# First chunk of an expert loop moved between one-hot groups, gathers one chunk later, and a final norm spread over the end

## The chip, the cores and the metric

One NeuronCore of a Trainium2 chip runs the whole program. The number that counts is the device time of one execution in microseconds. Five engines work side by side, each with its own instruction order: TensorE (PE, with its weight loads PEld), VectorE (DVE), ScalarE (ACT), GpSimd (POOL) and SyncE (SP). They wait for each other on semaphores. DMA transfers are issued by SP, ACT and POOL, and 16 DMA engines carry them.

## What is computed

The program is one inference step of an encoder layer on 640 tokens (512 of a new stream, 128 of running streams) of width 2048: a mixer (convolution and gated delta rule), then an expert retrieval, then a final RMS norm. Only the retrieval and the final norm are touched here:

```python
idx = ...      # per token 8 heads x 16 experts of 16384, by product keys
gate = softmax(s_fin)
hid = einsum('pd,phkd->phk', xb, u[idx])
act = gelu(hid) * gate
x = x + einsum('phk,phkd->pd', act, v[idx])
y = rms_norm(x, norm_final_g)
```

The tables `u` and `v` (called the first and the second table below) have 16384 rows of 2048 f32 each.

## The kernel before, in words

The mixer and the key search take the first 2739 us. Then a second block of code begins, and the change lies in it alone. It treats the 640 tokens in two ways at once. For 384 tokens (three "dense" tiles of 128) the whole tables are multiplied on PE, and a gate matrix that is zero where an expert was not chosen masks the result. For the other 256 tokens (two "gather" tiles) only the chosen rows are fetched from DRAM by POOL's indirect DMAs, and DVE does the arithmetic.

**One-hot stage.** The gate matrix `gates_dram` (128 x 128 experts x 384 tokens) is built in 48 groups of 8 tokens. Per group DVE writes two one-hot tiles (L1754, L1755) and scales half of one (L1758), ACT scales the other half (`weigh`, L1694), PE multiplies them (8 matmuls, L1637), and ACT copies the result from `ps` into a staging tile (L1705). There are two one-hot buffers and two staging tiles. Six groups fill a stage of 48 tokens; SP then writes it (3 MB, in runs of 192 bytes, L1595). A staging tile is used again only when its write has landed, so ACT waits at a stage's start for the write of two stages earlier. At the end DVE waits for all eight writes, since the staging tiles lie where the accumulator `accT` will be, and clears it (L1761).

**Expert loop.** The 128 blocks of 128 experts go in 32 chunks of 4. In a chunk there are 8 steps `j`. A step has one unit of the first table: SP loads 512 KB (L1605), ACT rounds it into `whi` (L1713), DVE forms the rest `wlo` (L1775), PE does 24 matmuls in three products (L1653, L1654, L1657). Two units make one tile of hidden values; ACT applies gelu (L1719), SP loads the gate rows (L1609), and DVE multiplies them into `aT` (L1781). The second table follows one chunk behind: ACT issues the load of 512 KB (L1727), PE does 16 matmul instructions (L1669), DVE adds two results to `accT` (L1788). Beside it each step has a gather of one row per token of the first table and one of the second (1 MB each, L1861), a dot product on DVE (L1808) and a scaled addition (L1818).

The order is written out by hand in `phases`: chunk 0 with the first table alone, 31 full chunks in two loops, and a last one with the second table alone. The waits are counts on semaphores; `wait_count` is such a wait plus an increment of a pacing semaphore.

**Final norm.** When all is added, SP loads the gain and the residual rows of the dense tiles (4 MB, L1613, L1614), PE transposes `accT` (L1680), and DVE, tile by tile, adds (L1845), sums the squares (L1830), takes the reciprocal of ACT's square root and scales (L1837). SP writes each tile out (L1618).

## Times and profile before

| | us |
|---|---|
| median of 3 runs (range) | 5391.13 (5389.76 to 5395.6) |
| the profiled execution | 5387.43, its span 5385.6 |
| PE busy | 5092.4 (95%) |
| DVE busy | 3040.9 (56%) |
| ACT, POOL busy | 816.0, 931.5 |
| start of the second block | 2739.2 |
| last gate matrix group copied | 2906.3 |
| first matmul of the second table | 2975.9 |
| last matmul of the second table | 5335.6 |

The page's lines on the 40 slices of the span, to be read as busy tenths of each slice (a slice is 134.6 us); the last line is what the DMAs moved:

```profile
PE   7999998999999899989945999999999999999996
PEld 5555555877777577987745777777777777777774
DVE  1465653333332111026886777777777777777776
...
PEclk8999999999999999999988999999999999999998
DMA  2111111111120223221169988998899988899995
GB/s 104 66 56 66 63 45 51 55 52 62 52 79 34 93 101 133 79 102 56 53 102 200 384 344 340 352 350 346 339 350 355 351 350 345 340 352 349 346 350 220
```

The one-hot stage lies in slices 21 and 22, the expert loop in slices 22 to 40, the final norm in the last. A group of matmuls is named by its line; "idle before" is the time for which its engine had nothing to do ahead of these instructions, followed by what ended the wait.

### The profile page before, as it was taken

What the parts mean: (1) busy time and instruction counts of PE and PEld (TensorE: products, weight loads), DVE (VectorE), ACT (ScalarE), POOL (GpSimd) and SP (SyncE); (2) the same over time, 40 slices, a digit from 0 to 9 for tenths busy, and PEclk for the clock granted to TensorE, in tenths of its full rate; (3) what the DMA queues carried; (4) which work ended last, traced back from release to release, by engine and by line L of the source; (5) the groups of instructions that cost most, each with busy time, mean ns of one, the idle gap of its engine ahead of it and who ended that gap; (6) DMA issues with size and microseconds to landing.
All of it is one profiled execution on the core that took longest, in us unless ns stands there. A gap on an engine that the chain in (4) does not pass through costs nothing. (4 is left out here: it accounts for less than half of the span.)

```text
span 5385.6 us, 70851 instructions
## 1 busy us (share of the span) xinstructions
PE 5092.4 (95%) x23085; PEld 3817.4 (71%) x23085; DVE 3040.9 (56%) x3960; ACT 816.0 (15%) x1196; POOL 931.5 (17%) x760
## 2 busy tenths in 40 slices
PE   7999998999999899989945999999999999999996
PEld 5555555877777577987745777777777777777774
DVE  1465653333332111026886777777777777777776
ACT  1111111111111000121144111111111111111110
POOL 0000000000000000310000333233332333333330
PEclk8999999999999999999988999999999999999998
DMA  2111111111120223221169988998899988899995
GB/s 104 66 56 66 63 45 51 55 52 62 52 79 34 93 101 133 79 102 56 53 102 200 384 344 340 352 350 346 339 350 355 351 350 345 340 352 349 346 350 220
DMA packets 331074, 1059.35 MB, mean 197 GB/s; under 512 B 153744, under 2 KB 170512, under 8 KB 245264
## 3 DMA queue, kind: packets, MB, share of 16 engines
q0 software_dynamic: 74752, 538.99, 25.9%
q1 hardware_dynamic: 219280, 383.99, 21.5%
q10 hardware_dynamic: 36864, 134.23, 6.6%
q8 instruction: 82, 1.34, 0.1%
q14 instruction: 96, 0.79, 0.0%
HBM read 1002.74 MB, written 54.39 MB: 196 GB/s over the span
## 5 line engine op out<-in xcount | busy, mean ns | idle before, releaser
L1669 PE MATMUL ps<-aT,work 128*128 128x384 f32 x4096 | 1366.5, 487 | 9.3 <-DMA work<-in_v_units 5.3
L1669 PEld LDWEIGHTS ps<-aT,work 128*128 128x128 f32 x4096 | 772.5, 190 | 492.5 <-issue 20.5
L1653 PE MATMUL ps<-xhi,whi 128*128 128x384 f32 x2048 | 758.5, 370 | 26.6 <-ACT whi L1713 26.6
L1654 PE MATMUL ps<-xlo,whi 128*128 128x384 f32 x2048 | 685.6, 335 | 0.0
L365 PE MATMUL ps<-arena 128*128 128x512 f32 x1280 | 657.6, 596 | 7.7 <-DVEq L775 7.7
L1861 POOL DMA_INDIRECT work<-in_peer_u,cur_u x256 | 435.9, 1703 | 1185.4 <-DVE hid L1808 1178.3
L1818 DVE SCALAR_TENSOR_TENSOR keep<-work,act_w,keep 128x2048 f32<-128x2048 f32 x256 | 600.8, 2347 | 12.8 <-DMA work<-in_peer_v,cur_v 11.5
L1808 DVE CUSTOM_DVE_ANT_0 work<-work,keep 128x2048 f32<-128x2048 f32 x256 | 584.9, 2285 | 24.0 <-DMA work<-in_peer_u,cur_u 23.2
L1713 ACT ACTIVATE whi<-work 128x1024 fp32r<-128x1024 f32 x256 | 270.8, 1058 | 2033.8 <-PE ps L1657 1968.4
L411 PE MATMUL ps<-arena 128*128 128x320 f32 x1920 | 535.0, 433 | 2.1 <-issue 1.6
L1775 DVE TENSOR_TENSOR wlo<-work,whi 128x1024 fp32r<-128x1024 f32 x256 | 313.0, 1223 | 374.9 <-ACT whi L1713 331.3
L366 PEld LDWEIGHTS ps<-arena 128*128 128x128 f32 x1280 | 243.9, 191 | 307.3 <-issue 307.3
L411 PEld LDWEIGHTS ps<-arena 128*128 128x128 f32 x1920 | 357.0, 190 | 140.3 <-issue 5.2
L1653 PEld LDWEIGHTS ps<-xhi,whi 128*128 128x128 f32 x2048 | 385.7, 188 | 59.8 <-issue 27.1
L1654 PEld LDWEIGHTS ps<-xlo,whi 128*128 128x128 f32 x2048 | 385.8, 188 | 32.7
L1657 PE MATMUL ps<-xhi,wlo 128*128 128x384 f32 x2048 | 396.2, 334 | 0.8 <-DVE wlo L1775 0.8
L1788 DVE TENSOR_TENSOR work<-work,ps 128x384 f32<-128x384 f32 x512 | 271.3, 550 | 220.2 <-PE ps L1669 204.2
L1861 POOL DMA_INDIRECT work<-in_peer_v,cur_v x256 | 307.1, 1199 | 392.3 <-DVE keep L1818 346.4
L1657 PEld LDWEIGHTS ps<-xhi,wlo 128*128 128x128 f32 x2048 | 358.6, 188 | 1.0 <-issue 1.0
L1184 PE MATMUL ps<-keep 128*128 128x320 f32 x1024 | 278.1, 435 | 24.7 <-PEq L1033 24.7
L826 DVE SCALAR_TENSOR_TENSOR arena<-arena,par 128x880 f32<-128x880 f32 x232 | 263.4, 1135 | 56.2 <-DVE arena L826 54.1
L1271 PE MATMUL ps<-d_x,keep 128*128 128x320 f32 x1024 | 280.0, 434 | 3.9 <-DVE d_x L1376 3.9
(284 smaller groups left out, 4840.8 us busy)
## 6 DMA issues: line engine op xcount, KB each, us to landing
work<-in_u_units SPq DMA_DIRECT2D x256, 512.0 KB
work<-in_v_units ACTq DMA_DIRECT2D x256, 512.0 KB
keep<-in_w_units SPq DMA_DIRECT2D x58, 1024.0 KB, 4.8
arena<-in_w_group SPq DMA_DIRECT2D x40, 1024.0 KB, 4.8
arena<-in_w_units SPq DMA_DIRECT2D x30, 1024.0 KB, 4.9
gates_dram<-work SPq DMA_DIRECT2D x8, 3072.0 KB, 21.7
gbuf<-gates_dram SPq DMA_DIRECT2D x128, 192.0 KB
keep<-gates_T SPq DMA_DIRECT2D x32, 320.0 KB, 3.2
```

Source lines behind the costliest of these rows:

```text
L365: pe.matmul(out[:, 0:NP_TOK], w[:, k, :], src[:, k, 0:NP_TOK], start=k == 0, stop=k == n - 1)
L411: m = pe.matmul(ps[0][:, half * 512:half * 512 + HT], homes[r][:, k, :], xnT[:, k, half * HT:half * HT + HT], start=k == 0, stop=k == KD - 1)
L1184: m = pe.matmul(ps[2 * r + j][:, o:o + c.stop - c.start], w3[:, 8 * j + k, :], x[:, k, c], start=k == 0, stop=k == 7)
L1271: m = pe.matmul(ps[r][:, o:o + c.stop - c.start], w3[:, k, :], x2[:, k, c], start=k == 0, stop=k == KD - 1)
L1653: pe.matmul(out, h3[:, k, :], xhi[:, 8 * half + k, :], start=half == 0 and k == 0, stop=False)
L1654: pe.matmul(out, h3[:, k, :], xlo[:, 8 * half + k, :], start=False, stop=False)
L1657: mmi = pe.matmul(out, l3[:, k, :], xhi[:, 8 * half + k, :], start=False, stop=half == 1 and k == 7)
L1669: mmi = pe.matmul(out, w4[:, q, e, :], aT[:, (1 - par) * ET + e, :], start=e == 0, stop=e == ET - 1)
L1775: v.tensor_tensor(wlo[:, r, :], uraw[r], whi[:, r, :].bitcast(F32), ALU.subtract).then_inc(lo_done, 1)
L1808: v.tensor_tensor_reduce(out=urow[j % 2], in0=urow[j % 2], in1=xg[:, ut, :], scale=1.0, scalar=0.0, op0=ALU.mult, op1=ALU.add, accum_out=h ...
L1818: v.scalar_tensor_tensor(x1g[:, vt, :], vrow[j % 2], act_w2[:, j:j + 1], x1g[:, vt, :], ALU.mult, ALU.add).then_inc(v_used, 1)
L1861: pool.indirect_dma_start(out=dst, out_offset=None, in_=table, in_offset=bass.IndirectOffsetOnAxis(ap=cur, axis=0)).then_inc(ld, 16)
```

## The change

Three things are edited.

1. **First chunk.** The first table's units of chunk 0 no longer have a phase of their own. Each of the 8 units stands behind three one-hot groups on PE, and its `wlo` behind the first of the three on DVE. The remaining 24 groups follow. Its units are loaded into four buffers `pre` in the place where the gather tiles' rows will lie; the staging tiles and one-hot tiles are moved to other places of `work`. The gate of chunk 0 is not loaded block by block: DVE multiplies the stages 4 to 7 straight from the staging tiles (`times_stage`), and the stages 0 to 3 from one load of 4 x 192 columns (`g0_ld`). The accumulator is no longer cleared: chunk 1 copies instead of adding.
2. **Gathers.** The first-table gathers of a step now stand in chunks 1 to 32 and those of the second table in chunks 2 to 33, each one chunk later than before. Chunk 33 has second-table gathers alone.
3. **Final norm.** The loads of the residual rows and the gain start when the last unit of the first table is done, into the place of the tokens' split values. DVE's additions and scalings of the dense tiles stand between the eight gather additions of chunk 33. The sums of squares are ACT's (`Square` with `accum_out`), which also takes the square root with scale and bias.

```diff
-        stage = [wk(0, NK, GTOK), wk(NK * GTOK, NK, GTOK)]
-        OH = 2 * NK * GTOK
-        oneh = [[wk(OH + (2 * i + q) * GB * NK, GB, NK) for q in range(2)] for i in range(2)]
+        stage = [wk(0, NK, GTOK), wk(ROWS + D, NK, GTOK)]
+        oneh = [[wk(RAW + (2 * (1 - i) + q) * GB * NK, GB, NK) for q in range(2)] for i in range(2)]
...
         def phases(eng, phase):
-            phase(0, 0, 0, 0, True, False)
...
+            phase(1, 1, 0, None, True)
+            with eng.Fori(0, HALF // 2 - 1) as i:
+                phase(i * 2 + 2, 0, 0, 0, True)
+                phase(i * 2 + 3, 1, 0, 0, True)
...
+            phase(LAST, 1, 1, 1, True)
+            phase(CHUNKS, 0, 1, 1, False)
...
         def _(sp):
+            for m in range(PRE):
+                pre_load(m)
...
             for n in range(NGG):
+                for m in ((4 + 2 * n, 5 + 2 * n) if n < 2 else range(NU, NU + PRE) if n == HALVES else ()):
+                    pre_next(m)
                 sp.wait_ge(g_evac, (n + 1) * NBB + 2)
+                if n == HALVES:
+                    sp.wait_ge(g_out[0], 16 * (HALVES // 2))
                 sp.dma_start(gates_dram.rearrange("i j t -> j i t")[:, :, n * GTOK:(n + 1) * GTOK], stage[n % 2]).then_inc(g_out[n % 2], 16)
+                if n == HALVES:
+                    sp.wait_ge(g_out[1], 16 * (HALVES // 2))
+                    sp.dma_start(gbuf[:].rearrange("p a t -> p (a t)").rearrange("p (e t) -> p e t", e=ET),
+                                 gates_dram[0:ET, :, 0:HALVES * GTOK].rearrange("e j t -> j e t")).then_inc(g0_ld, 16)
...
+                if is_first(c):
+                    pre_next(NU + 4)
+                    pre_next(NU + 5)
+                    for n in range(2):
+                        sp.wait_ge(g_out[n], 16 * (NGG // 2))
+                    for e in range(ET):
+                        sp.wait_ge(a_done, ET + e + 1)
+                        gate_load(ET + e, e % 2)
+                        if e < 2:
+                            pre_next(NU + 6 + e)
+                    sp.wait_ge(lo_done, 2 * NU + 2)
+                    sp.dma_start(rows2[:, 0:GT * D], x1_spill[:, DT * D:]).then_inc(x1g_ld, 16)
...
         def _(pe):
+            with pe.Fori(0, NU // 4) as i:
+                for u in range(4):
+                    for g in range(3):
+                        group(i * 12 + (u * 3 + g), (u * 3 + g) % 2)
+                    first_table(i * 4 + u, u % 2, i * 2 + u // 2, u // 2)
...
         def _(act):
                     if q + 1 < NQ:
                         weigh(q + 1)
...
                     act.activation(stage[n % 2][:, :, b * GB:(b + 1) * GB],
                                    ps[2 + q % 2][:].rearrange("p (b i) -> p i b", b=GB), ACT.Copy).then_inc(g_evac, 1)
+                    unit = q // 3 - 1
+                    if q % 3 == 0 and 0 <= unit < NU:
+                        if unit + 2 < NU:
+                            high_pre(unit + 2)
+                        if unit % 2:
+                            e = unit // 2
+                            act.wait_ge(unit_free, 2 * e + 4)
+                            act.activation(aT[:, e, :], ps[0][:, e % 2 * 512:e % 2 * 512 + TD], ACT.Gelu_apprx_tanh).then_inc(gelu_done, 1)
...
+            for i in range(TILES):
+                act.wait_ge(f_ready, i + 1)
+                act.activation(fin_junk, fin_rows(FIN_ORDER[i]), ACT.Square, accum_out=fin_small[:, 0, i:i + 1]).then_inc(f_sq, 1)
...
         def _(v):
+            gather_coef(LASTV)
+            gather_add(LASTV, 0, 1)
+            v.wait_ge(f_ld, 32)
+            dense(0)
+            gather_add(LASTV, 1, 1)
+            dense(1)
+            result(0)
...
```

In the instruction order, three places matter. The first is SP at the start of the second block. Before, two loads (L1590, L1591), the eight gate writes (L1595) and then chunk 0's units (L1605) and gate rows (L1609):

```order
L1590 DMA keep<-x_spill 128x4096
L1591 DMA keep<-xg_spill 128x4096
L1595 DMA gates_dram<-work 128x128x48 x8
L1605 DMA work<-in_u_units 128x1024 x2
L1609 DMA gbuf<-gates_dram 128x384
```
After, L1606 is a unit of the first table, L1619 the rows of the gather tiles, L1627 a gate write, L1630 the load for chunk 0's gates and L1615 a gate row block of chunk 1:

```order
L1606 DMA keep<-in_u_units 128x1024 x4
L1619 DMA keep<-xg_spill 128x4096
L1606 DMA keep<-in_u_units 128x1024 x2
L1627 DMA gates_dram<-work 128x128x48
L1606 DMA keep<-in_u_units 128x1024 x2
L1627 DMA gates_dram<-work 128x128x48 x3
L1606 DMA keep<-in_u_units 128x1024 x4
L1627 DMA gates_dram<-work 128x128x48
L1630 DMA gbuf<-gates_dram 128x4x192
L1627 DMA gates_dram<-work 128x128x48 x3
L1606 DMA keep<-in_u_units 128x1024 x2
L1615 DMA gbuf<-gates_dram 128x384
```
Fourteen unit loads are in these rows now, on the same queue as the writes, four of them between the fourth and the fifth write.

The second place is DVE in the one-hot stage. Before, the loop body holds a group's three operations (with L1754, L1755, L1758):

```order
L1754 ISA
L1754 TENSOR_TENSOR work<-iota_k,work 128x1024
L1755 ISA
L1755 TENSOR_TENSOR work<-iota_k,work 128x1024
L1758 ISA
L1758 TENSOR_TENSOR work<-work 128x512
L1544 REGISTER_ALU
```
After, L1853, L1854 and L1857 are those three, and L1862 is `wlo` of a unit:

```order
L1853 TENSOR_TENSOR work<-iota_k,work 128x1024
L1854 ISA
L1854 TENSOR_TENSOR work<-iota_k,work 128x1024
L1857 ISA
L1857 TENSOR_TENSOR work<-work 128x512
L1545 ISA
L1862 TENSOR_TENSOR wlo<-keep,whi 128x1024
```
One `wlo` comes to stand behind every third group.

The third place is DVE at the end. Before, behind the last scaled addition (L1818) and the last two additions to `accT` (L1788), the final norm of the first tile (L1830, L1835, L1837) and of the next:

```order
L1818 SCALAR_TENSOR_TENSOR keep<-work,act_w,keep 128x2048
L1788 TENSOR_TENSOR work<-work,ps 128x384 x2
L1830 ISA work,fin_small<-keep 128x2048
L1830 ISA fin_small 128x1
L1835 RECIPROCAL fin_small<-fin_small 128x1
L1837 SCALAR_TENSOR_TENSOR keep<-keep,fin_small,work 128x2048
L1830 ISA work,fin_small<-keep 128x2048
```
After, L1931 is the scaled addition of a gathered row, L1980 the addition of a dense tile, L1971 and L1973 the reciprocal and the scaling:

```order
L1918 TENSOR_TENSOR work<-work,ps 128x384 x2
L1924 TENSOR_TENSOR act_w<-act_w,sel 128x8
L1931 SCALAR_TENSOR_TENSOR keep<-work,act_w,keep 128x2048
L1980 TENSOR_TENSOR keep<-keep,ps 128x1024 x2
L1931 SCALAR_TENSOR_TENSOR keep<-work,act_w,keep 128x2048
L1980 TENSOR_TENSOR keep<-keep,ps 128x1024 x2
L1971 RECIPROCAL fin_small<-fin_small 128x1
L1973 SCALAR_TENSOR_TENSOR keep<-keep,fin_small 128x2048
L1931 SCALAR_TENSOR_TENSOR keep<-work,act_w,keep 128x2048
```
The sums of squares are gone from DVE, and the final norm of dense tiles stands between gather additions that in the order before came ahead of it.

## Rows read from the trace of the kernel before

**Rows 1.** Busy time by stage; columns: engines' busy us, PEclk, DMA share, GB/s.
```profile
2931.00:2976.00 45.00, 39.70 (x217) 38.86 (x217) 30.78 (x28) 12.55 (x15) 12.09 (x11) 0.96 0.89 343
...
2976.00:3050.00 74.00, 74.00 (x309) 56.36 (x310) 57.27 (x57) 10.29 (x14) 26.00 (x22) 0.98 1.00 401
...
3125.00:5284.00 2159.00, 2156.89 (x9248) 1663.27 (x9247) 1602.85 (x1534) 289.49 (x373) 747.35 (x576) 1.00 0.90 347
...
5284.00:5325.00 41.00, 37.52 (x117) 21.48 (x115) 21.76 (x24) 0.92 (x3) 6.79 (x8) 1.00 0.66 234
```

**Rows 2.** Chain that ended last: start us, us, what; expert loop.
```profile
2975.94 6.83 PE ps L1669 x16
...
4154.46 5.16 PE ps L1669 x16
...
4163.78 5.16 PE ps L1669 x16
```

**Rows 3.** Timeline of ACT in the one-hot stage: start us, us, instruction [idle before].
```profile
2764.74 1.02 ACT L1705 ACTIVATE work<-ps 128x1024 f32<-128x1024 f32 x1
...
2770.49 1.02 ACT L1705 ACTIVATE work<-ps 128x1024 f32<-128x1024 f32 x1
...
2807.04 1.28 ACT L1694 ACTIVATE work<-work 128x128 f32<-128x128 f32 x4 [6.80 <-DMA gates_dram<-work]
...
2888.57 1.28 ACT L1694 ACTIVATE work<-work 128x128 f32<-128x128 f32 x4 [6.77 <-DMA gates_dram<-work]
...
2905.24 1.02 ACT L1705 ACTIVATE work<-ps 128x1024 f32<-128x1024 f32 x1 [1.85 <-PE ps L1637]
```

**Rows 4.** The eight gate writes: time to landing, and two 5 us windows.
```profile
DMA to landing us min/median/max: 18.2/21.7/29.2
...
2775.00:2780.00 5.00, 3.30 (x28) 2.98 (x27) 5.00 (x6) 4.33 (x10) 0.00 (x0) 1.00 0.94 187
...
2795.00:2800.00 5.00, 3.33 (x28) 2.98 (x26) 5.00 (x6) 4.37 (x10) 0.00 (x0) 1.00 1.54 145
```

**Rows 5.** Timeline of PE: one one-hot group, two unit starts.
```profile
2759.81 2.02 PE L1637 MATMUL ps<-work 128*128 128x128 f32 x16 [0.85 <-DVE work L1758]
...
2937.05 0.33 PE L1653 MATMUL ps<-xhi,whi 128*128 128x384 f32 x1
...
2941.21 0.33 PE L1653 MATMUL ps<-xhi,whi 128*128 128x384 f32 x1
```

**Rows 6.** Groups of instructions from 2700 us on: count, busy us, mean ns, idle before.
```profile
L1818 DVE SCALAR_TENSOR_TENSOR keep<-work,act_w,keep 128x2048 f32<-128x2048 f32 x256 | 600.8, 2347 | 12.8 <-DMA work<-in_peer_v,cur_v 11.5 <-DVE act_w L1800 0.4
...
L1808 DVE CUSTOM_DVE_ANT_0 work<-work,keep 128x2048 f32<-128x2048 f32 x256 | 584.9, 2285 | 24.0 <-DMA work<-in_peer_u,cur_u 23.2 <-issue 0.6
...
L1775 DVE TENSOR_TENSOR wlo<-work,whi 128x1024 fp32r<-128x1024 f32 x256 | 313.0, 1223 | 374.9 <-ACT whi L1713 331.3 <-issue 43.4 <-DVE work L1761 0.2
...
L1788 DVE TENSOR_TENSOR work<-work,ps 128x384 f32<-128x384 f32 x512 | 271.3, 550 | 220.2 <-PE ps L1669 204.2 <-DVE work L1788 15.4
...
L1713 ACT ACTIVATE whi<-work 128x1024 fp32r<-128x1024 f32 x256 | 270.8, 1058 | 2033.8 <-PE ps L1657 1968.4 <-DMA work<-in_u_units 48.9 <-issue 16.5
...
L1845 DVE TENSOR_TENSOR work<-work,ps 128x1024 f32<-128x1024 f32 x6 | 7.0, 1213 | 0.0
```

**Rows 7.** Timeline of PE at the end of the loop.
```profile
5284.63 20.80 PE L1669 MATMUL ps<-aT,work 128*128 128x384 f32 x64
...
5336.56 3.71 PE L1680 MATMUL ps<-cst,work 128*128 128x128 f32 x32 [0.96 <-DVEq L1826]
```

**Rows 8.** Timeline of POOL and DVE at the end.
```profile
5294.84 0.94 POOL L1861 DMA_INDIRECT work<-in_peer_v,cur_v  x1 [9.03 <-DVE keep L1818]
...
5301.35 2.35 DVE L1818 SCALAR_TENSOR_TENSOR keep<-work,act_w,keep 128x2048 f32<-128x2048 f32 x1 [0.26 <-DMA work<-in_peer_v,cur_v]
...
5348.63 2.29 DVE L1830 CUSTOM_DVE_ANT_0 work<-keep 128x2048 f32<-128x2048 f32 x1 [12.21 <-DMA work<-x_spill]
...
5378.96 2.35 DVE L1837 SCALAR_TENSOR_TENSOR work<-work,fin_small 128x2048 f32<-128x2048 f32 x1
```

## Prediction before the change was run

> **What bounds the kernel now.** I read the table of stages first. From 2931 us on PE is nearly always busy: 2156.89 of the 2159 us from 3125 to 5284, at a granted clock of 1.00, which is 2.4 GHz [rows 1]. The chain that ended last says the same: it is PE alone, and its second-table groups stand 9.32 us apart (4154.46 to 4163.78) [rows 2]. DMA runs at 0.90 and 347 GB/s there, so it is close behind [rows 1]. The change takes no matmul out of this loop, so a gain can only come from its two ends.
>
> *The start.* In the timeline of ACT a one-hot group takes 2.87 us (2764.74 to 2770.49 for two). Two stages begin late, for a gate write: 6.80 us idle at 2807.04, 6.77 us at 2888.57. The last group is copied at 2905.24 + 1.02 = 2906.3 [rows 3]. The second table's first matmul follows at 2975.94 [rows 2]. These 69.7 us hold the landing of the last write, the clearing of `accT`, and eight units of the first table at 4.16 us of PE (2937.05 to 2941.21) [rows 5].
>
> *The end.* Behind the loop's last full step come 64 second-table instructions from 5284.63, a step being 16 in 5.2 us (20.80/4), so the last phase begins at 5289.8. The transposes start at 5336.56 [rows 7]. DVE waits 12.21 us for the residual rows until 5348.63 and starts its last scaling at 5378.96, which takes 2.35 us, to 5381.3 [rows 8]; the output's write takes the remaining 4.3 us to the span's end at 5385.6. From 5289.8 on that is 95.8 us.
>
> **The change, part by part.**
>
> *First chunk among the groups.* On PE three groups (2.02 us each) and a unit are 10.2 us [rows 5]; on DVE three groups and `wlo` (1.22) 9.8 us [rows 3, 6]. Neither sets the pace, since there are only two one-hot buffers. When a unit ends, PE does group 3u+3 (2.0). ACT copies it (1.02), rounds a unit (1.06), does gelu for every second unit (384 columns, at the rate of those 1.06 us for 1024 some 0.4, so 0.2 a unit), and only then scales the row of group 3u+5 (1.28), so PE can start that group some 3.6 us after group 3u+3 [rows 3, 6]. The cycle is 4.16 + 2.0 + 3.6 + 2.0 = 11.8 us against 8.6 for three groups alone: a unit costs 3.2 us, not 4.2, and not nothing. Group 23 would be copied at 2764.74 + 18 x 2.87 + 1.0 = 2817.4 without a stall; seven units ahead of it add 22.4: 2840.
>
> *The writes.* In the trace a write takes 18.2 to 29.2 us to land. It goes in two speeds, 187 GB/s at share 0.94 and 145 GB/s at share 1.54 [rows 4]: 3.146 MB take 16.8 or 21.7 us. With a stage 22 us long in the first half no write stops ACT. In the second half a stage is again 17.2 us, shorter than the writes. On SP's queue write 3 (issued at 2840, landed 2858) is followed by four unit loads (2.1 MB, 5.2 us at 401 GB/s [rows 1]), then write 4 (18.2: 2882), then the load for chunk 0's gates (2 us), then write 5 (the slow kind, 22 to 24: 2908). Stage 7 may start when write 5 has landed, and lasts from 2888.57 to 2906.3 in the trace, 17.7 us [rows 3]: ACT is done at 2925.7. PE's last group is 1.0 earlier, and unit 8 needs 4.2 more: the second table starts at 2929. Without that queue the half would take 24 x 2.87 = 69 plus some 5 us of added DVE work (three quarter-width products, `wlo`, a product of 768 columns) less the same 1.0 and plus the 4.2: 2917. Both ends stay in the range; I take 2928, since stages 3 and 7 of the trace waited just so.
> The Trainium skill, "DMA: Bandwidth & Descriptors", section "Queues, rings and completion order", says that each engine takes the descriptors of one ring in order. Without this rule the unit loads would run beside write 4 and the start would be nearer to 2922; the trace agrees with the rule so far as a write issued behind another shows the longest landing, 29.2 us.
>
> *Chunk 1.* Its gate rows and its units 12 to 15 come behind write 7, which is issued at 2926 behind write 6 and lands near 2950. DVE wants the gate at step 2 (2947) and stalls till about 2953, but PE needs what lies behind it only at step 3 (2956): I count 2 us. No second-table gathers run in this chunk (8 MB less), which covers the write. The copy instead of the addition, the indices, and the order in the loop bodies change nothing on PE: from 2975.94 to 5289.8 are 2313.9 us, and they remain. The last phase begins at 2928 + 2314 + 2 = 5244.
>
> *Last phase with both gathers.* A step now has on DVE 2.29 + 0.08 + 2 x 0.55 + 2.35 = 5.8 us [rows 6], on PE 5.2. It moves 2 x 1.05 MB of rows and 0.52 MB of table. With two buffers of each kind filled at the start, 6 steps x 2.62 = 15.7 MB are left, 2.1 MB for the two first rows of the next chunk, and 4.2 MB of gain and residual rows: 22 MB. The highest rate of a stage is 401 GB/s [rows 1]: 55 us. Bounds: 46 us if DVE sets the pace, 63 if all 25.2 MB count. I take 54, for before 46.8 (5289.8 to 5336.56).
> The fit of the Trainium skill in the section "Anatomy of one DMA — SWDGE (gpsimd) path" of the same page is 2.0 us plus bytes at 436 GB/s: 52.5 us, an estimate. No stage of the trace reaches that rate.
>
> *Last gathers and norm.* From 5348.63 to 5378.96 DVE did 5 dot products (2.29), 6 dense additions (1.21) and 4 scalings (2.35), 28.1 us [rows 6, 8]; 2.2 are left for five reciprocals with their waits on ACT, 0.44 each. Now 8 gather additions x 2.35, 6 dense ones x 1.21 and 5 scalings x 2.79 are 18.8 + 7.3 + 14.0 = 40.1 us. A gather takes 6.5 us from issue to use (5294.84 to 5301.35, where DVE waited for it) [rows 8], and gathers 5 and 7 have only one scaling and one addition, 5 us, ahead of them: 1.5 us each. The squares are ACT's: 2048 columns at twice 1.06 us [rows 6] lie under DVE's work, that of the last tile under the scaling before it. Sum 43 (39 to 48), plus the output 4.3. The 12.21 us of waiting for the rows are gone, and five dot products too, but eight gathers with their additions have moved behind the loop. Together the end is 54 + 43 + 4.3 = 101.3 instead of 95.8: it loses 5.5 us.
>
> *Sum.* The end of the span is 5244 + 101.3 = 5345.3, 40.3 below 5385.6: 47.9 won up to the second table's start, less 2 in chunk 1 and 5.5 at the end. The profiled execution (5387.4) lies 3.7 below the median of the runs shown (5391.1); I subtract 40.3 from the median: 5351.
>
> **The rivals.**
> *A, the forecast:* the start gains some 46, the end loses a few: 5351 (5339 to 5363). Chance 0.46.
> *B, the end is cheap too:* the loads spread well, the last phase is DVE's 46 us, the tail 39, the start at 2917: 11 + 8 + 4 + 2 = 25 us better, 5326. For it: DMA had room in the first chunk alone (343 GB/s, share 0.89) [rows 1]. Against: there DVE waited for gathers. Chance 0.18.
> *C, the queue hits PE:* write 7 is waited for by unit 12 and the gate rows, PE stands still 10 to 15 us in chunk 1, and in the last phase 63 us are needed: 12 + 9 more, 5372. For it: all of SP's loads stand behind the writes. Against: unit 12 is wanted 28 us after the start. Chance 0.21.
> *D, the overlap doesn't come:* the units stand beside the groups in the code, but each hand-over makes PE wait, so a unit costs its whole 4.2 and 2 us of turn-round, 3 us more each: 24 more, 5375. For it: in the trace ACT is busy 2.3 of 2.87 us already, so it has little room. Chance 0.1.
> *E, slower:* PE's granted clock in the loop. It is 1.00 over 2159 us [rows 1]; PE is now without the pauses before the loop. Each per cent less costs 23 us over 2314 us; the sum turns from 1.8 per cent on, and at 3 per cent the time is 5420. Nothing in the trace speaks for it but that DMA, DVE and PE are all high at once. Chance 0.05.
>
> **How the numbers follow.** A measurement of this kernel tells about 0.2% (10.8 us) from no change: faster means below 5380.3. A, B, C and D hold 0.95, of which 0.02 go to no change for the upper tails of C and D. Of E's 0.05, 0.03 are slower; a smaller drop of the clock leaves 0.01 each for no change and for faster. That makes 0.94 faster, 0.03 same, 0.03 slower. The range of 8 in 10 reaches from B's middle to above C: 5326 to 5376, which leaves out the better half of B, the tail of D, and E.
>
> **What would show each step.** In the changed profile: first-table units between the one-hot groups 11 to 12.5 us apart; ACT's idle time at the start of the stages 6 and 7 laid to a gate write, none at the starts of 2 to 5; the first second-table matmul 178 to 193 us behind the block's start (2739 before); steps of 9.32 us in the loop; no idle time of PE over 5 us in chunk 1; the last phase 50 to 58 us with DMA share near 1; behind its last matmul 44 to 50 us to the end; ACT's squares off the chain. I am wrong if the steps in the loop are longer than 9.4 us, if the start is past 2935, or if the end is longer than 112 us.

## The result, and the profile after

| | before | after |
|---|---|---|
| median of 6 runs each (range) | 5391.91 (5385.97 to 5395.6) | 5370.59 (5368.39 to 5375.19) |
| ratio, 95% interval | | 0.9963 (0.9952 to 0.9974) |
| span of the profiled execution | 5385.6 | 5369.0 |
| first matmul of the second table | 2975.94 | 2937.19 |
| last phase begins | 5289.8 | 5252.9 |
| transposes start | 5336.56 | 5314.74 |

The change makes the kernel 0.37% faster: 21.3 us by the medians, 16.6 us by the two profiled spans. The forecast was 40. The start won 38.8 us, and most of it was still there when the last phase began (36.9); then the end gave back 20.3 (116.1 us from there to the end of the span, 95.8 before).

The slices of the page after the change, PE in busy tenths, with the granted clock and what the DMAs moved:

```profile
PE   7999998999999899989967999999999999999995
...
PEclk8999999999999999999979999999999999999997
...
GB/s 105 67 57 66 58 50 52 55 52 62 52 70 44 90 93 126 91 110 55 55 92 178 350 349 341 340 344 367 349 346 341 343 362 350 347 340 342 363 344 294
```
PEclk has a 7 in slice 21, where the one-hot groups and the units now lie together, and a 7 in the last one. Both have to do with what follows.

**Against the forecast's dates.** All in us, from the profiled execution after:

| place | forecast | measured | late by |
|---|---|---|---|
| second table's first matmul | 2928 | 2937.19 | 9.2 |
| last phase begins | 5244 | 5252.9 | 8.9 |
| transposes start (last phase 54, 61.8) | 5298 | 5314.7 | 16.7 |
| end of the span (tail 47.3, 54.3) | 5345.3 | 5369.0 | 23.7 |

Three places account for it: the start (9.2), the last phase (7.8), the tail (7.0). Two of the three signs that the prediction had named for being wrong came: the start lies past 2935 us, and the end takes 116.1 us and not at most 112. The third, steps in the loop longer than 9.4 us, did not.

**The one-hot stage.** Timeline of PE after (start us, us, instructions, idle before), where L1683 is a one-hot group, which took 2.02 us for 16 instructions in [rows 5]:

```profile
2760.47 3.73 PE L1683 MATMUL ps<-work 128*128 128x128 f32 x32
2766.08 3.04 PE L1683 MATMUL ps<-work 128*128 128x128 f32 x16 [1.88 <-DVE work L1857]
...
2780.94 3.45 PE L1683 MATMUL ps<-work 128*128 128x128 f32 x16 [3.48 <-ACT work L1750]
...
2807.48 3.44 PE L1683 MATMUL ps<-work 128*128 128x128 f32 x16 [2.05 <-ACT work L1750]
```
The longest of these pauses holds something that the others don't. ScalarE needs another table for its first gelu, and loads it on the way to the scaling (L1750) that PE waits for:

```profile
2777.70 1.28 ACT L1788 ACT_TABLE_LOAD   x1
```
Windows of the same stretch (busy us of PE, PEld, DVE, ACT, POOL; PEclk, DMA share, GB/s), first the whole first half, then the second row above alone:

```profile
2762.00:2844.00 82.00, 68.77 (x440) 67.80 (x439) 59.32 (x60) 48.27 (x101) 0.00 (x0) 0.88 0.96 123
2765.40:2768.74 3.34, 2.66 (x16) 2.69 (x17) 3.34 (x5) 2.37 (x6) 0.00 (x0) 0.72 0.00 0
```
PE waits ahead of every third group: 1.88 us where VectorE ends the wait, 2.05 where ScalarE does, and 3.48 once, with the table load. Behind the pause of the second row its clock is granted at 0.72: partly at 1.2, partly at 2.4 GHz. The groups behind the first six pauses take 2.9 to 3.6 us instead of 2.02. Three groups and a unit take 13.56 us (ACT copies group 3 at 2762.45 and group 21 at 2843.80; 81.35/6), not 11.8.

Timeline of ACT after, the two stages that wait for a gate write (five did before, for 6.80 and 6.77 us [rows 3], 4.95, 1.08 and 1.05):

```profile
2891.14 1.28 ACT L1750 ACTIVATE work<-work 128x128 f32<-128x128 f32 x4 [1.13 <-DMA gates_dram<-work]
...
2915.76 1.28 ACT L1750 ACTIVATE work<-work 128x128 f32<-128x128 f32 x4 [6.16 <-DMA gates_dram<-work]
```

**Chunk 1.** PE's second-table steps, and two of DVE's three longest waits in the same stretch of the kernel after (the third, of 8.31 us for a gathered row, ends at 2943.96):

```profile
2937.19 5.40 PE L1724 MATMUL ps<-aT,work 128*128 128x384 f32 x16 [0.72 <-DMA work<-in_v_units]
...
2946.59 5.32 PE L1724 MATMUL ps<-aT,work 128*128 128x384 f32 x16
...
2959.61 7.99 PE L1724 MATMUL ps<-aT,work 128*128 128x384 f32 x16 [3.53 <-DVE work L1916]
...
2972.31 5.40 PE L1724 MATMUL ps<-aT,work 128*128 128x384 f32 x16 [0.54 <-DVE work L1916]
```
```profile
2956.69 2.29 DVE L1952 CUSTOM_DVE_ANT_0 work<-work,keep 128x2048 f32<-128x2048 f32 x1 [9.30 <-DMA work<-in_peer_u,cur_u]
...
2968.93 0.56 DVE L1908 TENSOR_TENSOR aT<-hbuf,gbuf 128x384 f32<-128x384 f32 x1 [7.87 <-DMA gbuf<-gates_dram]
```
Three steps of 9.32 would have led from 2937.19 to 2965.15; the fourth starts at 2972.31, 7.2 us late. L1916 is the copy of a result to the accumulator. It stands behind the dot product (L1952) of its step, and that waits 9.30 us for a gathered row. The pause costs more than its 3.53 us here, as the step behind it takes 7.99 us instead of 5.32, at a mean granted clock of 0.67 (2959.6 to 2967.6). The last row is the gate of the fourth step, whose rows could be loaded only when write 7 had landed (2960.6).

**Last phase.** PE after:

```profile
5267.80 12.76 PE L1724 MATMUL ps<-aT,work 128*128 128x384 f32 x32 [9.55 <-DMA work<-in_v_units]
5281.68 10.56 PE L1724 MATMUL ps<-aT,work 128*128 128x384 f32 x32 [1.12 <-DVE work L1918]
5296.56 17.31 PE L1724 MATMUL ps<-aT,work 128*128 128x384 f32 x48 [4.32 <-DMA work<-in_v_units]
5314.74 3.71 PE L1735 MATMUL ps<-cst,work 128*128 128x128 f32 x32 [0.87 <-DVE work L1918]
```
and windows of it, the last for the whole phase:

```profile
5265.00:5275.00 10.00, 7.20 (x16) 4.12 (x17) 5.21 (x4) 0.00 (x0) 1.87 (x2) 0.64 1.02 419
5275.00:5285.00 10.00, 8.88 (x29) 4.98 (x28) 9.34 (x8) 0.00 (x0) 5.01 (x2) 1.00 0.78 291
5305.00:5315.00 10.00, 9.13 (x30) 5.01 (x29) 8.02 (x9) 0.92 (x2) 3.05 (x2) 1.00 0.56 185
5252.90:5314.74 61.84, 45.98 (x129) 25.67 (x128) 45.39 (x44) 0.66 (x2) 23.17 (x17) 0.89 0.88 346
```
PE waits for blocks of the second table. The phase moves 61.84 x 346 = 21.4 MB; the forecast had 22. But it moves them at 346 GB/s on average, not at 401: 419 while the residual rows are in flight, 291 and 185 later, when DMA has gaps (share 0.78 and 0.56). On PE the phase is eight steps at 5.24 us (10.48 for two at full clock), 41.9 us; 15.9 us of waiting (9.55 + 1.12 + 4.32 + 0.87); and 4.1 us more of busy time (45.98), as the clock falls behind the long waits (0.64 from 5265 to 5275). Most gathers are issued when VectorE has freed a buffer; one such wait late in the phase:

```profile
5307.42 2.11 POOL L2020 DMA_INDIRECT work<-in_peer_v,cur_v  x1 [7.38 <-DVE keep L1931]
```

**Tail.** DVE after, its two waits in the tail, with POOL's issue of the gather that the first waits for:

```profile
5344.73 2.35 DVE L1931 SCALAR_TENSOR_TENSOR keep<-work,act_w,keep 128x2048 f32<-128x2048 f32 x1 [5.35 <-DMA work<-in_peer_v,cur_v]
...
5357.14 2.35 DVE L1931 SCALAR_TENSOR_TENSOR keep<-work,act_w,keep 128x2048 f32<-128x2048 f32 x1 [5.33 <-DMA work<-in_peer_v,cur_v]
```
```profile
5335.47 2.46 POOL L2020 DMA_INDIRECT work<-in_peer_v,cur_v  x1 [3.94 <-DVE keep L1931]
```
From issue to use it takes 9.3 us (5335.47 to 5344.73); the forecast took 6.5 from [rows 8]. It lands 9.0 us behind its issue. The gather issued next, at 5340.19 in 0.94 us, lands after 7.4, so POOL's longer issue can be some 1.6 us of the difference.

### The profile page after: what moved, and what is told of

Read it like the earlier page. It is cut to its first block and busy times, and to the rows that moved or that the text cites. A ratio compares the mean times of both kernels' runs of the same rounds, so it can differ in the third digit from the quotient of the medians.

```text
span 5369.0 us, 70429 instructions
## 1 busy us (share of the span) xinstructions
PE 5096.3 (95%) x23085; PEld 3823.6 (71%) x23085; DVE 3025.8 (56%) x3952; ACT 823.9 (15%) x1206; POOL 909.9 (17%) x760
## 5 line engine op out<-in xcount | busy, mean ns | idle before, releaser
L1931 DVE SCALAR_TENSOR_TENSOR keep<-work,act_w,keep 128x2048 f32<-128x2048 f32 x256 | 601.6, 2350 | 23.3 <-DMA work<-in_peer_v,cur_v 21.9
L1952 DVE CUSTOM_DVE_ANT_0 work<-work,keep 128x2048 f32<-128x2048 f32 x256 | 585.1, 2285 | 34.9 <-DMA work<-in_peer_u,cur_u 23.5
L2020 POOL DMA_INDIRECT work<-in_peer_u,cur_u x256 | 395.3, 1544 | 1191.3 <-DVE hid L1952 1183.6
L1796 ACT ACTIVATE whi<-work 128x1024 fp32r<-128x1024 f32 x240 | 253.8, 1058 | 1936.0 <-PE ps L1699 1919.6
L1902 DVE TENSOR_TENSOR wlo<-work,whi 128x1024 fp32r<-128x1024 f32 x240 | 293.6, 1223 | 370.8 <-ACT whi L1796 350.0
L2020 POOL DMA_INDIRECT work<-in_peer_v,cur_v x256 | 323.9, 1265 | 428.8 <-DVE keep L1931 388.6
```

The costliest lines, as they stand in the source:

```text
L1902: v.tensor_tensor(wlo[:, r, :], uraw[r], whi[:, r, :].bitcast(F32), ALU.subtract).then_inc(lo_done, 1)
L1931: v.scalar_tensor_tensor(x1g[:, t, :], vrow[j % 2], act_w2[:, j:j + 1], x1g[:, t, :], ALU.mult, ALU.add).then_inc(v_used, 1)
L1952: v.tensor_tensor_reduce(out=row, in0=row, in1=xg[:, ut, :], scale=1.0, scalar=0.0, op0=ALU.mult, op1=ALU.add, accum_out=hid[:, j:j + 1]). ...
L2020: pool.indirect_dma_start(out=dst, out_offset=None, in_=table, in_offset=bass.IndirectOffsetOnAxis(ap=cur, axis=0)).then_inc(ld, 16)
```

## Experiments

Each kernel is the changed one with the edit shown. Where there is one run, its time is one execution; the dates in the traces carry the argument, since kernels with nothing edited ahead of a place agree there: within 4 us at the second table's start (2934.8 to 2938.7 in six traces), within 2 us at the last phase's (5252.6 to 5254.5 in five). Part of the scatter at the start comes from ahead of the change: the first one-hot group of the block starts anywhere from 2744.1 to 2748.3 us. From there to the second table's first matmul the same six traces take 189.5 to 191.2 us, the changed kernel 190.5 (2746.68 to 2937.19). The kernel before stood at 5388.46, 5391.66 and 5390.93 us (medians) beside the three series.

### Is it the clock, or the order on ScalarE?

**Matmuls of no use in PE's pause** (e1_dummy):

```diff
                     for g in range(3):
                         group(i * 12 + (u * 3 + g), (u * 3 + g) % 2)
+                        if g == 1:
+                            for k in range(11):
+                                pe.matmul(ps[1][:, 0:TD], xhi[:, k, 0:P], xhi[:, k, :], start=True, stop=True)
```


> The changed kernel with 11 more matmuls on TensorE in every unit cycle of the one-hot stage: their results go to a bank nobody reads, and they stand where TensorE pauses (behind the second of the three groups). In the changed kernel a cycle of three groups and one unit takes 13.5 us, a pause of 1.9 to 3.5 us is followed by a granted clock of 0.72 to 0.78, the third group lasts 3.0 to 3.6 us instead of 2.0, and the unit 4.9 instead of 4.2. Theory 'clock': the pause costs the clock, and that is what the cycle lost against the forecast of 11.8. Then with the pause filled the third group lasts 2.0, the unit 4.2, and the cycle falls to 11.7 to 12.3 us although TensorE does 1.9 us more work in it; the second table begins 5 to 9 us earlier. Rival 'hand-over': the cycle is set by what VectorE and ScalarE do between two groups. Then it stays at 13.3 to 14 us or grows.

Measured: 5362.32 us, span 5360.8. A cycle takes 11.99 us, the second table starts at 2926.82, the last phase at 5242.6. Timeline of PE and window of the first half in this kernel (L1708 are the added ones):

```profile
2761.12 3.73 PE L1683 MATMUL ps<-work 128*128 128x128 f32 x32
2764.61 2.16 PE L1708 MATMUL ps<-xhi 128*128 128x384 f32 x11
2766.74 2.02 PE L1683 MATMUL ps<-work 128*128 128x128 f32 x16
```
```profile
2762.00:2834.00 72.00, 70.15 (x501) 68.46 (x500) 59.16 (x60) 48.09 (x100) 0.00 (x0) 1.00 1.02 133
```
The clock stays at 1.00, the group is back at 2.02 us, and the start comes 10.4 us earlier, more than the 5 to 9 expected, though PE has more to do. The added work did not change when the third group may start: 5.6 us behind the pair in both kernels (2761.12 to 2766.74 here, 2760.47 to 2766.08 in the changed one). What shrank is the time behind it. So the start was late because of the clock behind the pauses: 1.57 of the 1.76 us by which a cycle missed the forecast. A cycle without the table load is 11.66 us here (2761.12 to 2772.78), close to the 11.8 of the forecast; the one with it takes 13.26.

**ScalarE copies a group ahead of the next weighing** (e2_act):

```diff
-                    act.wait_ge(g_mm, q + 3)
-                    act.activation(stage[n % 2][:, :, b * GB:(b + 1) * GB],
-                                   ps[2 + q % 2][:].rearrange("p (b i) -> p i b", b=GB), ACT.Copy).then_inc(g_evac, 1)
-                    unit = q // 3 - 1
-                    if q % 3 == 0 and 0 <= unit < NU:
+                    done = q - 1
+                    unit = done // 3 - 1
+                    if done % 3 == 0 and 0 <= unit < NU:
...
+                    act.wait_ge(g_mm, q + 3)
+                    act.activation(stage[n % 2][:, :, b * GB:(b + 1) * GB],
+                                   ps[2 + q % 2][:].rearrange("p (b i) -> p i b", b=GB), ACT.Copy).then_inc(g_evac, 1)
```
(The edit does a unit's rounding and gelu one place later, ahead of the copy of the next group.)

> The changed kernel with ScalarE's rounding of a unit and its gelu in the one-hot stage moved behind the scaling of the next group's row. In the changed kernel TensorE's pause ahead of the third group ends with ScalarE in every second cycle (3.5 us idle) and with VectorE in the others (1.9 us). Theory 'ScalarE's order sets the cycle', as the forecast had it: all pauses fall to VectorE's 1.9 us or less and the cycle falls from 13.5 to 12 us or less, 8 to 12 us in the whole. Rival 'clock': only the long pauses shorten, the short ones stay with their low clock, and the cycle falls by 0.7 to 1.0 us to 12.5 to 12.8, some 5 to 7 us in the whole.

Measured: 5366.6 us, span 5365.0, a cycle 13.00 us, the second table at 2931.23. That is 6.0 us earlier, but this execution's one-hot groups start 2.6 us earlier too (2744.08 for 2746.68), so 3.4 us are won between them. Every pause is 1.9 us now, and the mean clock of the stretch is 0.89 (0.88 in the changed kernel). Two of its groups behind such a pause, with VectorE's operation (L1858) ending the wait:

```profile
2776.74 2.71 PE L1683 MATMUL ps<-work 128*128 128x128 f32 x16 [1.88 <-DVE work L1858]
...
2789.98 2.02 PE L1683 MATMUL ps<-work 128*128 128x128 f32 x16 [1.88 <-DVE work L1858]
```
Of the 0.56 us that a cycle lost, 0.24 lie in the cycle with the table load, which no longer holds PE up, and 0.27 in the one cycle whose clock stayed full behind the same pause (second row), which owes nothing to the order. So ScalarE's order is worth some 0.3 us a cycle, and the pause of 1.88 us isn't ScalarE's: with its work out of the way VectorE holds PE just as long.

### What bounds the last phase?

**The residual rows' load held back** (e3_hold), until ten of the sixteen second-table products of the last phase are done:

```diff
             sp.wait_ge(unit_free, CHUNKS * NU + 2)
+            sp.wait_ge(v_mm, (CHUNKS - 1) * KD + 4 + 10)
```


> The changed kernel with the 4 MB of gain and residual rows held back until half of the last phase's second-table products are done. In the changed kernel the last phase lasts 61.8 us (5252.9 to 5314.7), with TensorE waiting 9.55 and 4.32 us for a unit of the second table, which took 14.3 us from issue to landing at 400 to 419 GB/s. Theory 'the 4 MB push the table's units aside': the first wait falls to 3 us or less, and the last phase to 52 to 56 us; if the rows then land late, the wait appears ahead of the first dense addition. Rival 'the gathers alone fill the DMAs': the first wait stays above 6 us and the phase above 60 us.

Measured: 5373.76 us, span 5372.2. PE's first wait is gone, four waits of 1.8 to 4.4 us stand in its place, and the transposes start at 5316.67. The last phase takes 64.0 us and moves 63.97 x 337 = 21.6 MB: the same bytes, no sooner. The nine traces of the other experiments whose kernels leave this phase's code as it is show 59.9 to 64.7 us for it, so no effect of fetching the rows later can be told.

**Without the residual rows** (e6_nofin); this kernel leaves the residual out of the dense tiles' result:

```diff
-            sp.dma_start(fin_dense.rearrange("p t d -> p (t d)"), x1_spill[:, 0:DT * D]).then_inc(f_ld, 16)
...
-                    v.tensor_tensor(rows, rows, ps[(2 * t + half) % 4][:], ALU.add).then_inc(f_add, 1)
+                    v.tensor_copy(rows, ps[(2 * t + half) % 4][:]).then_inc(f_add, 1)
```


> Leaves out the load of 3 MB of residual rows of the dense tiles: the dense tiles are written without their residual (a copy in the place of an add). Theory (bytes bound the last phase): 3 MB at the 400 to 420 GB/s seen there are 7.5 us of DMA time, so the first pass's wait of 9.6 us shrinks or the second's, and the last phase shortens from 61.8 to about 54 us, which is what the forecast had; time about 5363. Rival (round trips of the gathers bound it: one gather's landing of 9 to 14 us with two buffers for each table): the phase stays within 2 us of 61.8, with the DMA share falling instead.

Measured: 5363.21 us, span 5361.6; the last phase runs from 5252.6 to 5306.33, 53.7 us. PE's first wait of it, and the window of the whole phase, in this kernel:

```profile
5259.13 10.56 PE L1723 MATMUL ps<-aT,work 128*128 128x384 f32 x32 [1.24 <-DMA work<-in_v_units]
```
```profile
5252.50:5306.30 53.80, 44.05 (x129) 24.59 (x127) 45.33 (x44) 0.90 (x2) 24.50 (x17) 0.97 0.88 337
```
3.1 MB less are 8.1 us less, about what these bytes take at 388 GB/s, and 53.7 us is clear of the 59.9 to 64.7 of the kernels with these bytes. So bytes count. But the forecast had counted them; that the phase without them lasts the 54 us which it gave the phase with them is chance. What it had too high is the rate, and that is no better here: 337 GB/s on average, with four waits for blocks (8.6 us in all). That the gathers' two buffers hold the rate down fits POOL's waits for VectorE, but no run gives this phase more buffers, and none fills PE's pauses in it: the cause of the low rate stays open.

### The tail

**Four gather buffers in the tail in place of two** (e4_deep): the two first-table buffers, which are free there, take every second pair of rows.

```diff
+                src = vrow[j % 2]
+                if type(c) is int and c == CHUNKS + 1:
+                    base = 8 * GRP * (CHUNKS - 1 if j % 4 < 2 else CHUNKS)
+                    src = (vrow if j % 4 < 2 else urow)[j % 2]
+                    wait_count(v, "dve", (v_ld if j % 4 < 2 else u_ld)[j % 2], base + 16 * (j // 4) + 16)
...
+                        other = tail and j % 4 > 1
+                        rows((urow if other else vrow)[j % 2], peer_v, cur_v[:, h, w:w + 1], (u_ld if other else v_ld)[j % 2])
```


> The changed kernel with four buffers instead of two for the rows gathered in the last chunk: the two of the first table, free by then, hold every third and fourth row. In the changed kernel DVE waits 5.35 and 5.33 us for the gathers 5 and 7, which take 9.0 us from issue to landing, and from the transposes to the end are 54.3 us. Theory 'latency': with two buffers a gather is issued only one addition and one scaling ahead of its use. With four no addition waits over 1 us, and the tail falls by 8 to 11 us to 43 to 46 us, the whole to about 5361. Rival 'the output writes fill the DMAs': the gathers stay late, the tail falls by less than 4 us.

Measured: 5362.72 us (4 runs, 5358.9 to 5365.72), 0.9947 (0.9931 to 0.9964) of the kernel before. The transposes start at 5315.60, 0.9 us later than in the changed kernel; from there to the end it takes 43.9 us instead of 54.3. DVE and POOL in this kernel:

```profile
5337.91 4.84 DVE L1937 SCALAR_TENSOR_TENSOR keep<-work,act_w,keep 128x2048 f32<-128x2048 f32 x2
```
```profile
5336.34 2.46 POOL L2026 DMA_INDIRECT work<-in_peer_v,cur_v  x1 [4.04 <-DVE keep L1937]
```
Two gathered additions now stand without a gap (4.84 us for two). The last gather is issued as slowly as before, but DVE needs it only some 11 us later. Without the two waits DVE's own work fits the forecast's: 43.9 with the output, where the sum of DVE's operations and the output was 40.1 + 4.3 = 44.4.

**The sums of squares back on VectorE** (e10_sq):

```diff
-                act.activation(fin_junk, fin_rows(FIN_ORDER[i]), ACT.Square, accum_out=fin_small[:, 0, i:i + 1]).then_inc(f_sq, 1)
-                act.wait_ge(f_sq, i + 1)
...
+                v.tensor_tensor_reduce(out=fin_junk, in0=rows, in1=rows, scale=1.0, scalar=0.0,
+                                       op0=ALU.mult, op1=ALU.add, accum_out=fin_small[:, 0, i:i + 1]).then_inc(f_sq, 1)
```


> The changed kernel, with the five sums of squares given back to VectorE (2.29 us each before the change) in the place of ScalarE's; nothing else is changed. Theory (the squares on ScalarE are off the path): they add 5 x 2.29 = 11.5 us to VectorE's work behind the loop, and from the transposes to the end it takes 54.3 + 11.5 = 66 us; time 5381. Rival (VectorE's two waits for gathered rows, 10.7 us together, would have held the squares): only the two squares of the gather tiles count, or fewer, and it takes 55 to 60 us; time 5371 to 5376.

Measured: 5382.57 us, span 5381.0, the tail 66.4 us. DVE in this kernel still has both waits, 5.54 us at the first gather and 5.33 at the second, and its last scaling starts at 5374.34:

```profile
5366.85 2.35 DVE L1929 SCALAR_TENSOR_TENSOR keep<-work,act_w,keep 128x2048 f32<-128x2048 f32 x1 [5.33 <-DMA work<-in_peer_v,cur_v]
...
5374.34 2.35 DVE L1979 SCALAR_TENSOR_TENSOR keep<-keep,fin_small 128x2048 f32<-128x2048 f32 x1
```
The waits could not hold the squares. A gather may only be issued when DVE releases its buffer, so work put ahead of that release moves the wait along instead of filling it. Moving the squares to ScalarE is worth some 12 us, three quarters of what the whole change wins in the spans (16.6).

### Chunk 1

**The copies to the accumulator ahead of the gate and the dot product** (e5_adds):

```diff
+                    if first and j:
+                        if j == 1:
+                            v.wait_ge(g_out[0], 16 * (NGG // 2))
+                        for q in range(2):
+                            add(c * KD + (2 * j - 2 + q - KD), 2 * j - 2 + q, first)
...
-                    if j:
+                    if j and not first:
```


> Here, in chunk 1, VectorE does the two copies to the accumulator of a step ahead of that step's gate and dot product; the number of copies, gates and gathers is unchanged. Theory (order on VectorE): TensorE's third and later steps of chunk 1 wait for a copy (3.5 and some 2 us in the changed kernel) because VectorE stands in the wait for a gather's rows (8.3 and 9.3 us) with the copies queued behind it. With the copies ahead, those waits of TensorE fall under 1 us and the last phase begins 5 to 7 us earlier than the changed kernel's 5252.9, so at about 5247, with nothing changed before 2937 and after the loop; time about 5364. Rival (gathers): the buffers of the gathers decide, so VectorE and the gathers fall behind instead, the loss turns up at chunk 2, and the last phase begins within 2 us of 5252.9.

Measured: 5363.6 us, span 5362.0. Timeline of PE and DVE in this kernel, third step of chunk 1:

```profile
2957.12 5.32 PE L1724 MATMUL ps<-aT,work 128*128 128x384 f32 x16
```
```profile
2957.77 2.29 DVE L1957 CUSTOM_DVE_ANT_0 work<-work,keep 128x2048 f32<-128x2048 f32 x1 [8.81 <-DMA work<-in_peer_u,cur_u]
```
DVE waits as long as before for the gathered row, but PE doesn't notice: the steps from 2938.40 on stand 9.3 to 9.4 us apart, and the last phase begins at 5247.9, 5.0 us earlier, although the second table started 1.2 later. So most of the loss in chunk 1 was the order on VectorE, not the transfers: from the second table's start to the last phase it takes 2309.5 us instead of 2315.7.

### The gate writes

**Writes of the second half in swapped places** (e8_align); in this kernel the tokens of stages 4 to 7 get each other's gates:

```diff
+            def at(n):
+
+                return n if n < 4 else n ^ 1
+
...
-                sp.dma_start(gates_dram.rearrange("i j t -> j i t")[:, :, n * GTOK:(n + 1) * GTOK], stage[n % 2]).then_inc(g_out[n % 2], 16)
+                sp.dma_start(gates_dram.rearrange("i j t -> j i t")[:, :, at(n) * GTOK:(at(n) + 1) * GTOK], stage[n % 2]).then_inc(g_out[n % 2], 16)
```


> The writes of stages 4 to 7 go to each other's column blocks (4 to 5's, 5 to 4's, 6 to 7's, 7 to 6's), so that the gates of those blocks are permuted in the output; count, size and time of issue of the writes are unchanged. In the traces writes 1, 2, 5, 6 move 145 GB/s and writes 0, 3, 4, 7 move 187 GB/s. Theory (the place in the output row, where a block starts, sets the speed): write 4 now takes about 24 to 25 us from issue to landing in place of 18.7, and ScalarE's stage 6 waits about 6 us in place of 1.1; write 5 takes about 18 us in place of 25.7, and the wait of 6.2 us ahead of stage 7 falls under 1 us; the sum is near the same, time 5366 to 5373. Rival (which staging tile, or what runs beside the write, sets it): 1.1 and 6.2 us as before.

Measured: 5382.84 us, span 5381.3. The chain of waits (start us, us, what), first the changed kernel's writes 5 and 7, then this one's writes 4 and 7:

```profile
2890.04 25.70 DMA gates_dram<-work
...
2933.37 27.25 DMA gates_dram<-work
```
```profile
2872.61 25.30 DMA gates_dram<-work
...
2933.30 33.29 DMA gates_dram<-work
```
and two windows of this kernel, in write 4 and in write 5:

```profile
2885.00:2890.00 5.00, 3.32 (x28) 2.96 (x26) 5.00 (x6) 4.36 (x10) 0.00 (x0) 1.00 1.54 145
...
2917.00:2922.00 5.00, 3.03 (x26) 2.71 (x25) 5.00 (x7) 3.82 (x9) 0.00 (x0) 1.00 0.94 187
```
The speeds went with the place: write 4 is the slow one now, stage 6 waits 7.71 us (1.13 before), and stage 7 waits no more (6.16 before). The second table starts at 2937.46, as before. What the expectation missed is the time: write 7, now a slow one, lands 33.3 us behind its issue, and it lies in chunk 1, beside that chunk's gathers and ahead of its gate rows. PE's third and fourth steps there wait 5.71 and 7.57 us for DVE's copies (3.53 and 0.54 in the changed kernel), and the whole is 12 us slower. Which write is slow matters, not only how many are.

**All four edits** (dummy matmuls, ScalarE's order, four buffers, copies first), run twice, e7_best and e7_again:

> Four edits on top of the changed kernel together: 11 matmuls of no use behind each second group, ScalarE's copy of a group ahead of the next weighing, four gather buffers in place of two in the tail, and chunk 1's copies to the accumulator ahead of its gates. Theory (the four causes are separate and add up): second table starts about 2926 (11 us earlier than 2937), chunk 1 gives back 5 us, tail 44 in place of 54, so the sum is 5370.6 - 11 - 5 - 10 = 5345, within 5340 to 5352. Rival (they share one cover, the DMA queues): an earlier start of chunk 1 meets the gate writes, the gathers fall behind, and the gain of the copies' order goes into waits for gathers; time 5352 to 5360.

> The version with the four edits a second time, as the one that the version with padded gate rows is compared with on the same chip. Theory: 5344 within 4 us, second table's first matmul at 2926.5, tail 43 to 44 us. Rival (its first median was a lucky chip): over 5350.

Measured: 5343.96 us (5 runs, 5337.09 to 5346.18), 0.9908 (0.9895 to 0.9922) of the kernel before; the second time 5344.49 (4 runs, 5342.49 to 5348.54), 0.9915 (0.9899 to 0.9932). The gains add up: the second table starts at 2926.49 and 2923.80, chunk 1 loses nothing, the tail is 43.8 us both times. The last phase did not shorten (64.7 and 63.1 us). With 5344 us the kernel is where the forecast wanted it (5351), by edits that the forecast did not have. The wait ahead of stage 7 remains, 4.35 and 3.49 us.

**Gate rows padded, so that each stage's 48 columns start at a multiple of 256 bytes** (e9_pad), on top of the four edits:

```diff
+GPAD = 64
...
-                sp.dma_start(gates_dram.rearrange("i j t -> j i t")[:, :, n * GTOK:(n + 1) * GTOK], stage[n % 2]).then_inc(g_out[n % 2], 16)
+                sp.dma_start(gates_dram.rearrange("i j t -> j i t")[:, :, n * GPAD:n * GPAD + GTOK], stage[n % 2]).then_inc(g_out[n % 2], 16)
...
```


> The version with the four edits, and in it the gate matrix in rows of 512 columns in DRAM, of which each stage's write fills 48 at the start of a block of 64 (256 bytes); the loads of the gates take the eight pieces of 192 bytes, so the values computed are the same. Theory (a write is slow where its 192-byte pieces cross a 256-byte boundary, as those at 192, 384, 960 and 1152 bytes of a row of 1536 do, and those at 0, 576, 768 and 1344 don't): all eight writes now run at 187 GB/s, the fifth wait ahead of stage 7 (4.35 us in the version with four edits) falls under 1 us, the second table starts 3 to 5 us earlier (2922 for 2926.5), and the time falls to 5339 to 5342, unless the 1024 small pieces of a gate load (128 before) cost steps in the loop. Rival (the pieces of a write always lie badly, and it was the stage's place in a row of 1536 that mattered for another reason): the writes run at 145 GB/s or lie between, the wait stays at 4 us or grows, time 5344 to 5352.

Measured: 5339.49 us (4 runs, 5339.04 to 5340.83), 0.9904 (0.9888 to 0.9921) of the kernel before, 5.0 us under e7_again on the same chip, whose runs don't overlap with it (e7_best, on another chip, had one run at 5337.09). Windows in write 5, e7_again first, e9_pad second (in write 1 the two move 145 and 187 GB/s as well):

```profile
2895.00:2900.00 5.00, 3.27 (x28) 2.95 (x27) 5.00 (x6) 4.14 (x9) 0.00 (x0) 1.00 1.54 145
```
```profile
2885.00:2890.00 5.00, 5.00 (x24) 5.00 (x25) 3.40 (x4) 2.30 (x5) 0.00 (x0) 0.50 0.94 187
```
The six windows taken within writes of this kernel show 186 to 189 GB/s. The wait ahead of stage 7 is gone, and the second table starts at 2919.89, 3.9 us earlier; 1.6 of these lie ahead of the change (the first one-hot group at 2744.28 for 2745.87), which leaves 2.3. When the last phase begins, 1.0 us is left (5233.0 for 5234.0), less than the head start. The loads of the gates, now in pieces of 192 bytes, take 8.9 us to land instead of 6.2; that these cost the rest was not tested. The last phase is 2.1 us shorter, which is within its scatter. So the speed of the writes is shown, and the 5.0 us between the medians too, but not that the one makes the other. By its median this is the fastest version measured.

## Why the prediction was wrong, point by point

- *What bounds the kernel, and what the loop keeps:* right. Steps of 9.32 us, clock 1.00 from 3100 to 5250. Rival E did not come.
- *First chunk among the groups:* the structure was right (two one-hot buffers set the pace), the size was not, and this is the largest miss. The term "the cycle is 4.16 + 2.0 + 3.6 + 2.0 = 11.8 us" measured 13.56. It took each duration of a group from rows at clock 1.00 [rows 5], while leaving PE a pause in every cycle. With the pause filled the cycle is 11.99 us. What remains is the table load ahead of the first gelu, which the forecast did not have (1.28 us on ScalarE; it makes one cycle of e1_dummy 13.26 us, where the others take some 11.7). The 3.6 us from one group to the next but one were right by size (5.6 less 2.0), but not by their cause: the forecast laid them to ScalarE's rounding and gelu, and e2_act, with these moved away, still shows them, held by VectorE. A unit cost 13.56 - 8.6 = 5.0 us, between the forecast's 3.2 and rival D's 6.2. Group 23 was copied at 2851 instead of 2840.
- *The writes:* right in kind. Stages 2 to 5 didn't wait, 6 and 7 did (1.13 and 6.16 us), and write 5 was the slow one (25.7 us from issue to landing, for 22 to 24). It landed at 2915.7 instead of 2908, as the whole half began late; of the 11 us of group 23, 7.6 were left when ACT was done (2933.3 for 2925.7). The two late stages that the prediction read from the trace before were five, one more of them long (4.95 us); its sum doesn't rest on the count.
- *Chunk 1:* the count "2 us" was 7.2. It looked at the gate rows and write 7, but the first stall came from the gathered rows, and what stood behind them on VectorE was the copy that PE waits for. Write 7 was late too: issued at 2933.4 and landed at 2960.6, for 2926 and near 2950. The date of the last phase hid the 5.2 us too much: the later steps lost 3.8 us less than in the trace before, and that trace's first step, 10.84 us, had held 1.4 more than this one's (9.40).
- *Last phase with both gathers:* the bytes were right (21.4 MB for 22), the rate was not: 346 GB/s for 401. "I take 54" took the highest rate of a stage for the whole phase. Why the rate is low stays open, and what the runs show is that the bytes count (e6_nofin) and that no effect of their date can be told (e3_hold). The upper bound of 63 was near, though it came from too many bytes and not from a lower rate. The estimate of 52.5 us, by the fit of the Trainium skill ("DMA: Bandwidth & Descriptors", section "Anatomy of one DMA — SWDGE (gpsimd) path"), was as short: the phase's mean was 346 GB/s, for 436 in that fit.
- *Last gathers and norm:* DVE's own work was right (43.9 us with the output without waits). The term "a gather takes 6.5 us from issue to use" was 9.3, so the two waits are 5.3 us each and not 1.5; e4_deep takes both away, and the tail falls by 10.4 us. The squares on ScalarE were off the path, as forecast.
- *Rival C* had the last phase (63) and a stall of PE in chunk 1, though of 7 us, and mostly by another way than write 7: the long wait (3.53 us) came from a gathered row, only the short one (0.54) from the gate rows behind that write. The forecast's range holds the time; its middle supposed each of these places to go at its best row.

## What to carry to other kernels

When a change leaves a matmul engine a short pause in each round of a loop, give the work behind the pause a second price at the lower clock, as not every pause brings it down, and try work of no use in the pause. In an order written by hand, put the operation that the bounding engine waits for ahead of one that waits for a transfer, and give gathers more buffers as soon as another user of buffers is done. A phase's transfers are priced by bytes over the rate of a stretch with the same hand-overs, not by the best rate of the trace.

## What the hardware did that I had not expected

- **The clock.** Pauses of 1.88 and 2.05 us, one in each round of some 13.3 us, came with groups of 2.9 to 3.6 us instead of 2.02 (0.72 granted in one of them, the levels 1.2 and 2.4 GHz mixed), and 3.53 us in chunk 1 made a step of 5.32 us take 7.99. The length of the pause alone doesn't decide: in e2_act the group behind one pause of 1.88 us took 2.02 us (2789.98), in the changed kernel so did the one behind 3.12 us (2897.90), and the pause of 1.57 us in e1_dummy, with the others filled, cost nothing that the rows show. The Trainium skill, "TensorE: Matmul & The Clock Gate", section "Part 1: The HAM clock gate (the "warmup" mystery)", says that the clock is held down by default and that only activity of the array releases it. The trace agrees, and e1_dummy shows that activity of no use serves.
- **Writes of 192-byte pieces.** Pieces at 0, 576, 768 and 1344 bytes of a row of 1536 went at 187 GB/s, those at 192, 384, 960 and 1152 at 145; swapped places swap the speeds (e8_align), and pieces at multiples of 256 are all fast (e9_pad). The slow ones are those that cross a multiple of 256 bytes. The Trainium skill, "DMA: Bandwidth & Descriptors", section "How a descriptor splits into AXI transactions", says of reads that a descriptor which starts off such a multiple begins with a transaction from the multiple below. If writes are split likewise, a crossing piece makes two transactions and any other one. The order of the two speeds agrees with that count, their ratio (187 to 145, or 1.29) is not that of two to one.
- **The slow issue of a gather.** Some gathers in the tail keep POOL busy for 2.46 us instead of 0.94 (5335.47 and 5347.89; in e4_deep 5336.34; in e10_sq 5345.00 and 5357.60). What they have in common wasn't tested, and it stays open.
